# Seven block products for the first feed-forward layer's down projection, and up and down weight slots in three alternating stretches

## The diff under test

The down projection of the first feed-forward layer is no longer one plain product. Output tiles are taken in four pairs q, contraction tiles in ten pairs, and tokens in two halves; each 2 x 2 x 2 block product is made from seven products of 128-blocks in place of eight, with sums of weight blocks and of activation blocks taken beforehand on GpSimd (Winograd's form). The ten pairs are worked in three stretches c of 3, 4 and 3 pairs, which stand behind up groups 16, 32 and 44. Accumulator `x` runs through products 0, 2, 4 and 6 of a pair; ScalarE copies it out after 0, 2 and 4 (`taps`), and VectorE adds taps and accumulators to `h`. Contraction tiles 20 and 21 keep the plain form, at the end of each q of the third stretch (product 7). The weight ring has four slots of hi and lo, eight blocks deep for the down part. Semaphores are renumbered and some merged. The second feed-forward layer is unchanged.

```diff
+UP_FIRST = (16, 32, 44)
+PAIRS = (3, 4, 3)
+PAIRS_BEFORE = (0, 3, 7)
+STEPS = (7, 7, 8)
+F_RING = 4
...
+def down_step(c, q, j=0):
+    return UP_FIRST[c] + 28 * c + STEPS[c] * q + j
...
+    B11, B21, B22, T1_AT, T2_AT, T3_AT, T4_AT = 0, 1, 3, 4, 2, 6, 5
+    A11, A12, A22, S1_AT, S2_AT, S3_AT, S4_AT = 0, 1, 5, 4, 2, 6, 3
+    SUM_ORDER = (S1_AT, S2_AT, S4_AT, S3_AT)
+    PLAIN = 7
+    RAW_BLOCK = {A11: (0, 0), A12: (0, 1), A22: (1, 1)}
+    POOL_LOWS = ((S4_AT, S3_AT), (S4_AT, S3_AT), SUM_ORDER)
...
+    def f_slot(g):
+
+        r = g % F_RING
+        return (w_hi[:, r, :], w_lo[:, r, :]) if r < 2 else (more_hi[:, r - 2, :], more_lo[:, r - 2, :])
+
+    def f_block(c, j):
+
+        at = 4 * P * (j % 2)
+        n = PAIRS[c] * P if j < PLAIN else 4 * P
+        return [v[:, at:at + n].rearrange("p (k m) -> p k m", m=P) for v in f_slot(j // 2)]
...
+    def accumulators(c, q):
+
+        a = down_at(c, q) + 2
+        b = a + 2 if (c, q) == (2, 3) else a + 1
+        return [psum[:, 2 * (a % 3) + n, 0:HALF] for n in range(2)] + [psum[:, 2 * (b % 3) + n, 0:HALF] for n in range(2)]
...
+        def ffn0_down(c, q):
+            at = down_at(c, q)
+            n = pairs_done(c, q)
+            x, y, z, v = accumulators(c, q)
+
+            def three(out, w, k, hi, lo, start=False, stop=False):
+                mm(out, w[0][:, k, :], hi, start=start, stop=False, skip_group_check=True)
+                mm(out, w[0][:, k, :], lo, start=False, stop=False, skip_group_check=True)
+                return mm(out, w[1][:, k, :], hi, start=False, stop=stop, skip_group_check=True)
+
+            def product(j, out, start, stop):
+                if j in POOL_LOWS[c]:
+                    pe.wait_ge(S["w_split_p"], lows_p(c, q, j))
+                else:
+                    pe.wait_ge(S["w_split_d"], lows_d(c, q, j))
+                w = f_block(c, j)
+                for k in range(PAIRS[c]):
+                    if q == 0 and j == 0:
+                        pe.wait_ge(S["p_lo_done"], 7 * (PAIRS_BEFORE[c] + k + 1))
+                    last = three(out, w, k, p_hi[:, k, j, :], p_lo[:, k, j, :], start and k == 0, stop and k == PAIRS[c] - 1)
+                last.then_inc(S["f_step"], 1)
+
+            accumulator_free(at)
+            product(0, x, True, False)
+            product(1, y, True, c < 2)
+            pe.wait_ge(S["d_tap"], 3 * n + 1)
+            product(2, x, False, False)
+            accumulator_free(at + (2 if (c, q) == (2, 3) else 1))
+            product(3, z, True, c < 2)
+            pe.wait_ge(S["d_tap"], 3 * n + 2)
+            product(4, x, False, False)
+            product(5, v, True, c < 2)
+            pe.wait_ge(S["d_tap"], 3 * n + 3)
+            product(6, x, False, c < 2)
+            if c < 2:
+                return
+            pe.wait_ge(S["w_split_d"], lows_d(c, q, PLAIN))
+            w = f_block(c, PLAIN)
+            for out, i, a in ((y, 0, 0), (v, 1, 0), (z, 0, 1), (x, 1, 1)):
+                if out is x:
+                    pe.wait_ge(S["d_added"], added(n, X_READ))
+                t = slice(a * HALF, (a + 1) * HALF)
+                for k in range(2):
+                    if q == 0:
+                        pe.wait_ge(S["a_ready"], k + 1)
+                    last = three(out, w, 2 * i + k, plain_tile(p_hi, 20 + k)[:, t], plain_tile(p_lo, 20 + k)[:, t], stop=k == 1)
+            last.then_inc(S["f_step"], 1)
+
+        def ffn0():
+            for g in range(N_UP):
+                if g in UP_FIRST:
+                    for q in range(4):
+                        ffn0_down(UP_FIRST.index(g), q)
+                ffn0_up(g)
+            for q in range(4):
+                ffn0_down(2, q)
...
+        def first_of_pair(p):
+
+            a = v_c[:, 1, :]
+            pool.wait_ge(S["prod_done"], 2 * p + 1)
+            if p:
+                pool.wait_ge(S["p_lo_done"], 7 * p)
+            g.tensor_tensor(x_sum[:, 0, :], a[:, HALF:T2], a[:, 0:HALF], ALU.subtract).then_inc(S["x_sum"], 1)
+            rest(p, B11, a[:, 0:HALF], 1)
+
+        def rest(p, j, src, n):
+            at = p - PAIRS_BEFORE[sum(b <= p for b in PAIRS_BEFORE) - 1]
+            pool.wait_ge(S["a_hi_done"], 7 * p + n)
+            g.tensor_tensor(p_lo[:, at, j, :], src, p_hi[:, at, j, :].bitcast(F32), ALU.subtract).then_inc(S["p_lo_done"], 1)
+
+        def second_of_pair(p):
+
+            a, b = v_c[:, 1, :], v_c[:, 3, :]
+            pool.wait_ge(S["prod_done"], 2 * p + 2)
+            g.tensor_tensor(x_sum[:, 2, :], b[:, HALF:T2], a[:, HALF:T2], ALU.subtract).then_inc(S["x_sum"], 1)
+            pool.wait_ge(S["x_sum"], 4 * p + 1)
+            g.tensor_tensor(x_sum[:, 1, :], b[:, HALF:T2], x_sum[:, 0, :], ALU.subtract).then_inc(S["x_sum"], 1)
+            pool.wait_ge(S["x_sum"], 4 * p + 3)
+            g.tensor_tensor(x_sum[:, 3, :], b[:, 0:HALF], x_sum[:, 1, :], ALU.subtract).then_inc(S["x_sum"], 1)
+            for n, (j, src) in enumerate(((T1_AT, x_sum[:, 0, :]), (B21, b[:, 0:HALF]), (B22, b[:, HALF:T2]),
+                                          (T3_AT, x_sum[:, 2, :]), (T2_AT, x_sum[:, 1, :]), (T4_AT, x_sum[:, 3, :]))):
+                rest(p, j, src, n + 2)
+
+        def weight_sums(c, q):
+
+            n = pairs_done(c, q)
+            at = down_at(c, q)
+            a11, a12, a21, a22 = (raw_block(c, q, i, j) for i in range(2) for j in range(2))
+            s1, s2, s4, s3 = (sum_block(c, j) for j in SUM_ORDER)
+            pool.wait_ge(*f_raw_loaded(at))
+            pool.wait_ge(*f_raw_loaded(at + 1))
+            if n:
+                e, r = divmod(n - 1, 4)
+                if S1_AT not in POOL_LOWS[e]:
+                    pool.wait_ge(S["w_split_d"], lows_d(e, r, S1_AT))
+                pool.wait_ge(S["w_split_p"], lows_p(e, r, S3_AT))
+            g.tensor_tensor(s1, a21, a22, ALU.add).then_inc(S["f_sum"], 1)
+            pool.wait_ge(S["f_sum"], 4 * n + 1)
+            g.tensor_tensor(s2, s1, a11, ALU.subtract).then_inc(S["f_sum"], 1)
+            pool.wait_ge(S["f_sum"], 4 * n + 2)
+            g.tensor_tensor(s4, a12, s2, ALU.subtract).then_inc(S["f_sum"], 1)
+            g.tensor_tensor(s3, a11, a21, ALU.subtract).then_inc(S["f_sum"], 1)
+
+        def sum_rests(c, q):
+
+            for j in (S2_AT, S4_AT, S1_AT, S3_AT):
+                if j in POOL_LOWS[c]:
+                    hi, lo = f_block(c, j)
+                    pool.wait_ge(S["w_hi_done"], f_high(down_step(c, q, j)))
+                    g.tensor_tensor(lo, sum_block(c, j), hi.bitcast(F32), ALU.subtract).then_inc(S["w_split_p"], 1)
+
+        def ffn0():
+            for c in range(3):
+                pairs = range(PAIRS_BEFORE[c], PAIRS_BEFORE[c] + PAIRS[c])
+                for p in pairs[:-1]:
+                    first_of_pair(p)
+                    second_of_pair(p)
+                weight_sums(c, 0)
+                first_of_pair(pairs[-1])
+                second_of_pair(pairs[-1])
+                sum_rests(c, 0)
+                for q in range(1, 4):
+                    weight_sums(c, q)
+                    sum_rests(c, q)
...
+        def down_high(c, q, j):
+
+            if q:
+                act.wait_ge(S["f_step"], down_step(c, q - 1, j) + 1)
+            else:
+                act.wait_ge(S["f_step"], up_step(UP_FIRST[c] - F_RING + j // 2) + 1)
+            hi = f_block(c, j)[0]
+            if j == PLAIN:
+                A(hi[:, 0:2, :], raw_plain(c, q, 0), ACT.Copy)
+                A(hi[:, 2:4, :], raw_plain(c, q, 1), ACT.Copy).then_inc(S["w_hi_done"], 1)
+                return
+            if j in RAW_BLOCK:
+                act.wait_ge(*f_raw_loaded(down_at(c, q) + RAW_BLOCK[j][0]))
+            else:
+                act.wait_ge(S["f_sum"], 4 * pairs_done(c, q) + SUM_ORDER.index(j) + 1)
+            A(hi, block_source(c, q, j), ACT.Copy).then_inc(S["w_hi_done"], 1)
...
+        def after_down(c, q, j):
+
+            if q < 3:
+                down_high(c, q + 1, j)
+            elif j in (1, 3, 5, 6) and c < 2:
+                up_high(UP_FIRST[c] + (1, 3, 5, 6).index(j))
+            elif j in (1, 3):
+                weight_high(act, S_DSA + j // 2)
+
+        def pair_high(p, j, src):
+            c = sum(b <= p for b in PAIRS_BEFORE) - 1
+            if c:
+                act.wait_ge(S["f_step"], down_step(c - 1, 3, STEPS[c - 1] - 1) + 1)
+            A(p_hi[:, p - PAIRS_BEFORE[c], j, :], src, ACT.Copy).then_inc(S["a_hi_done"], 1)
...
+        def ffn0_down(c, q):
+            n = pairs_done(c, q)
+            x = accumulators(c, q)[0]
+            for j in range(STEPS[c]):
+                if j in (0, 2, 4):
+                    if n >= 2:
+                        act.wait_ge(S["d_added"], added(n - 2, TAPS))
+                    act.wait_ge(S["f_step"], down_step(c, q, j) + 1)
+                    A(taps[:, n % 2, j // 2, :], x, ACT.Copy).then_inc(S["d_tap"], 1)
+                after_down(c, q, j)
+            if c == 2:
+                for k in range(2 * q, 2 * q + 2):
```

(197 more changed lines are left out.)

211 lines of the change are left out of this document (169 added, 42 removed).

## What the kernel has to compute

```python
def conv_ffn(h, w_up, conv_w, conv_b, w_down):
    u = h @ w_up
    T = u.shape[1]
    up = jnp.pad(u, ((0, 0), (CONV_WIDTH - 1, 0), (0, 0)))
    c = conv_b + sum(conv_w[j] * up[:, j:j + T] for j in range(CONV_WIDTH))
    g, val = jnp.split(c, 2, axis=-1)
    return (jax.nn.silu(g) * val) @ w_down
...
# the layer, as it is used: h is the residual stream
h = h + conv_ffn(rms_norm(h, g), w_up, conv_w, conv_b, w_down)
```

## Baseline

| what | value |
|---|---|
| time, median of 3 runs (lowest to highest) | 1818.94 us (1818.83 to 1821.61) |
| span of the profiled execution | 1818.3 us |
| PE busy | 1730.0 us (95%), 14497 matmuls |
| PEld busy | 1558.3 us (86%) |
| DVE busy | 1175.1 us (65%) |
| ACT busy | 632.4 us (35%) |
| POOL busy | 113.7 us (6%), 71 instructions |
| up projection of the first feed-forward layer | about 714 to 959 us in the span |
| its down projection | about 959 to 1086 us |

### Its profile

One profiled execution on the slowest core, in us unless ns is written; L12 is line 12 of the kernel. 1 busy time (PEld: TensorE's weight loads), 2 busy tenths in 40 slices (PEclk: granted clock), 3 DMA queues, 4 the chain that ended last, 5 costly groups with the idle time before them and its releaser, 6 DMA issues.

```text
span 1818.3 us, 33711 instructions
## 1 busy us (share of the span) xinstructions
PE 1730.0 (95%) x14497; PEld 1558.3 (86%) x14497; DVE 1175.1 (65%) x2059; ACT 632.4 (35%) x1094; POOL 113.7 (6%) x71
## 2 busy tenths in 40 slices
PE   7999989978998889999999999999899999999997
PEld 3777779768996589999999999799668999999886
DVE  5237695447556876887774336698885677777334
ACT  3254442242114653222222222322485322222222
POOL 0001012000000000000000003234211000000000
PEclk9999969989999999999999999999899999999999
DMA  7521400032431013322222323334101232223332
GB/s 306 168 81 57 176 2 5 13 105 69 138 110 47 1 36 104 95 89 89 91 93 94 105 94 99 96 113 133 59 2 36 91 96 93 90 89 92 102 105 70
DMA packets 52565, 160.57 MB, mean 88 GB/s; under 512 B 8400, under 2 KB 11472, under 8 KB 52288
## 3 DMA queue, kind: packets, MB, share of 16 engines
q1 hardware_dynamic: 48544, 152.76, 26.1%
q10 hardware_dynamic: 3872, 5.65, 1.2%
HBM read 146.32 MB, written 2.10 MB: 82 GB/s over the span
## 4 chain that ended last, share of the span: by engine, by line
PE 76%; DVE 9%; issue 1%; ACT 1%; ACTq 0%; DVEq 0%
PE banks L603 21%; PE banks L604 20%; PE banks L605 20%; PE banks L2072 3%; PE banks L656 1%; PE banks L669 1%; DVE stat L1376 1%; PE banks L689 1%; PE banks L1831 1%; PE banks L1833 1%; PE banks L1832 1%; PE banks L934 1%; PE banks L732 1%; DVE arena L1386 1%; DVE w_lo L1274 0%
## 5 line engine op out<-in xcount | busy, mean ns | idle before, releaser
L603 PE MATMUL banks<-hn_hi,w_hi 128*128 128x264 f32 (+1 forms) x2272 | 651.0, 287 | 18.5 <-DVE hn_lo L1281 11.7
L604 PE MATMUL banks<-hn_lo,w_hi 128*128 128x264 f32 (+1 forms) x2272 | 644.7, 284 | 0.0
L605 PE MATMUL banks<-hn_hi,w_lo 128*128 128x264 f32 (+1 forms) x2272 | 644.1, 283 | 0.0
L1014 ACT ACTIVATE w_hi<-raw 128x1024 fp32r<-128x1024 f32 x205 | 217.4, 1061 | 808.9 <-PE banks L605 799.9
L603 PEld LDWEIGHTS banks<-hn_hi,w_hi 128*128 128x128 f32 x2272 | 430.0, 189 | 30.7 <-issue 27.0
L604 PEld LDWEIGHTS banks<-hn_lo,w_hi 128*128 128x128 f32 x2272 | 431.1, 190 | 0.1
L605 PEld LDWEIGHTS banks<-hn_hi,w_lo 128*128 128x128 f32 x2272 | 428.7, 189 | 0.0
L1274 DVE TENSOR_TENSOR w_lo<-raw,w_hi 128x1024 fp32r<-128x1024 f32 x175 | 214.2, 1224 | 179.7 <-ACT w_hi L1014 179.7
L603 PE MATMUL banks<-a_hi,w_hi 128*128 128x264 f32 (+1 forms) x506 | 160.4, 317 | 1.6 <-DVE u_in L1550 0.8
L604 PE MATMUL banks<-a_lo,w_hi 128*128 128x264 f32 (+1 forms) x506 | 160.7, 318 | 0.0
L605 PE MATMUL banks<-a_hi,w_lo 128*128 128x264 f32 (+1 forms) x506 | 160.6, 317 | 0.0
(11 more groups left out here) (431 smaller groups left out, 2679.3 us busy)
## 6 DMA issues: line engine op xcount, KB each, us to landing
raw<-in_weights SPq DMA_DIRECT2D x207, 512.0 KB, 3.5
ring<-in_weights SPq DMA_DIRECT2D x50, 512.0 KB, 4.4
arena<-arena SPq DMA_DIRECT2D x80, 66.0 KB, 2.0
arena<-arena ACTq DMA_DIRECT2D x64, 66.0 KB, 2.5
arena<-in_gate_w SPq DMA_DIRECT2D x8, 512.0 KB, 3.5
h<-in_xT SPq DMA_DIRECT2D x2, 1024.0 KB, 6.4
arena<-in_alibi SPq DMA_DIRECT2D x1, 1024.0 KB, 7.8
out_t<-h SPq DMA_DIRECT2D x2, 512.0 KB, 2.9
```

Source lines behind the costliest of these rows:

```text
L603: mm(o, w[0][:, j, :], x[0][:, k, lo:hi], start=first, stop=False)
L604: mm(o, w[0][:, j, :], x[1][:, k, lo:hi], start=False, stop=False)
L605: ins_ = mm(o, w[1][:, j, :], x[0][:, k, lo:hi], start=False, stop=last)
L1014: nc.scalar.activation(split_at(n)[0], raw[:, j % RAW, :], ACT.Copy).then_inc(S["w_hi_done"], 1)
```

## Expected

TensorE, with no idle time and at full granted clock, was taken to bound the down projection. Sum: 1818.9 - 14.5 (fewer matmuls) + 11.1 (tap waits) + 0.5 (small waits) = 1816.0 us, range 1808 to 1825.

## Timing with the edit

Change in run time: +1.2%.

The kernel after takes 1843.03 us (median of 4 runs, 1841.18 to 1843.97), the kernel before 1819.83 us (median of 4 runs on the same chip). The ratio is 1.0123, 95% interval 1.0108 to 1.0137: 23.2 us slower.

A forecast was written before the change was run, and what follows sets the result against it.

The forecast's parts named there:

- 120 matmuls less, 14.5 us: Down projection, twenty contraction tiles: 840 matmuls in place of 960, so 14.5 us less, all of it on the path.
- ScalarE reaches the next pair's first tap only behind the norm tiles, three waits of 3.7 us, 11.1 us: Third stretch: tap ready 5.9 us after product 7, TensorE has 2.2 us of work, so waits 3.7 us, three times.
- GpSimd's sums run beside the matmuls and cost nothing, and VectorE, with some 6.7 us of work in a pair of 7.6 us, tolerates its small lag: Pairs with 3 contraction pairs: GpSimd's six 0.9 us pieces run beside matmuls; VectorE, near its limit, may lag 1-2 us.
- Small waits in the first stretch, 0.5 us: First stretch of the down projection: small waits adding 0.5 us to the forecast time.
- Named as the strongest other side, 1824 us: Semaphore latencies make the chain 7.5 us a pair; overloaded VectorE adds 1 us per first-stretch pair; about 1824 us; slower overall 0.22.

## Afterwards

### Why the prediction was wrong

The forecast was 1816 us, a small gain; the kernel became 23.2 us slower (1819.8 to 1843.0 us). The main cause is GpSimd's new sums and rests: wide GpSimd instructions make VectorE's instructions beside them longer, VectorE falls behind, TensorE waits for it, and its clock is lowered behind the longer waits. With these GpSimd instructions cut to 8 columns, which leaves most of the sums out, the kernel took 1821.0 us, 22.1 us less. The second cause is the program order in the third stretch, 11.9 us: with the norm tiles moved behind the next pair's taps, on ScalarE and VectorE, the kernel took 1831.1 us. With both edits it took 1810.0 us, 9.2 us faster than before.

- **120 matmuls less, 14.5 us: right.** An undisturbed stretch still has 497 matmuls in 60 us. With both causes out, the time fell by 9.2 us while 5.6 us of gaps and lowered clock were left.
- **ScalarE reaches the next pair's first tap only behind the norm tiles, three waits of 3.7 us, 11.1 us: right in mechanism, the size in part by luck.** They were 3.71, 3.71 and 2.83 us, 10.25 us. The chain of the first, in the kernel after:

```profile
1065.60 0.40 ACT L1365 ACTIVATE more_hi<-raw 128x256 fp32r<-128x256 f32 x1
1068.38 0.73 ACT L1322 ACTIVATE hn_hi<-h,cols 128x528 fp32r<-128x528 f32 x1 [2.38 <-DVE h L1982]
...
1070.18 0.63 ACT L1325 ACTIVATE sq<-h 128x528 f32<-128x528 f32 x1
1070.71 0.36 ACT L1426 ACTIVATE taps<-banks 128x264 f32<-128x264 f32 x1
```

  ScalarE rounds the plain block, waits 2.38 us for VectorE's adds, makes the norm tiles, and only then copies the tap; TensorE starts again at 1071.13 us. From the start of the rounding (1065.27 us) to the end of the tap that is 5.8 us, as forecast (5.9), though the steps that the forecast names add up to 5.5 to 6.3 us and not to 5.9. But one of VectorE's two subtractions in the chain took 1.23 us beside GpSimd, against 0.42 us where nothing lengthens it. With GpSimd's sums cut all three waits were 2.83 us, 8.5 us in sum: the first two reached 3.7 us only through a lengthening that the forecast did not have.
- **GpSimd's sums run beside the matmuls and cost nothing, and VectorE, with some 6.7 us of work in a pair of 7.6 us, tolerates its small lag: this step failed.** VectorE was sized by durations of the kernel before, where GpSimd does nothing in this place. (Five rests and nine adds scaled down from those durations make 5.5 us, not 6.7; with the durations that the new forms have when GpSimd is idle, 0.55 and 0.42 us, they make 6.5 us.) In the kernel after the rests of raw weights (384 or 512 elements) had a median of 1.10 us, and the adds from SBUF 1.23 us where GpSimd was busy throughout. From 700 to 1112 us VectorE was busy 345 us, against 300 us with GpSimd cut. Over the whole execution it was busy 1267.0 us, against 1175.1 us before and 1198.4 us with the sums cut and GpSimd kept busy by narrow instructions: of the 92 us more, some 23 us are VectorE's own new work and 69 us are lengthening. GpSimd's pieces of 384 elements, taken as 0.9 us, were 1.07 to 1.36 us in the mean. The Trainium skill's page "SBUF — State Buffer", section "Who interferes with whom", states that VectorE instructions with two SBUF inputs contend with GpSimd instructions that read SBUF, and those with at most one, outside its two-port modes, don't. The trace agrees: convolution step 0.77 to 1.15 us, and 0.70 us kept where an input comes from PSUM.
- **Small waits in the first stretch, 0.5 us: mis-sized.** They were 0.82, 2.25 and 0.88 us there and 0.49 and 2.23 us in the second stretch, and the third stretch, for which only the three norm waits were counted, begins with one of 6.70 us. At that place VectorE's rests and convolution of the last up group ran from 1047.6 to 1054.3 us in pieces of 0.72, 1.24, 1.22, 1.38, 1.38 and 0.71 us, and ScalarE's tap stood behind the rounding of its product. These six pieces are 3.0 us longer in sum than the same forms where nothing lengthens them. With GpSimd cut the wait was 3.68 us, 3.0 us less, and all the waits for VectorE were gone; the sum had no term for the 3.68 us that are left either, and no run with GpSimd cut took them away. With GpSimd's work in place, letting ScalarE take the tap first did not help: TensorE then waited 9.5 us for VectorE itself.
- **The granted clock was left out of the sum: 11.5 us missing.** Behind the waits of 2.23 us and more it was 0.5 for some microseconds (1.1 to 2.9 us lost each time); the two causes carry these losses with them.
- **Named as the strongest other side, 1824 us: right in direction, too small.** It had semaphore latencies lengthen the chain to the tap to 7.5 us and VectorE overloaded in the first stretch by 1 us a pair. The chain stayed at 5.8 us. VectorE was late in all three stretches, mostly where a stretch begins behind the last up groups, by the lengthening and not by its own work.

Was it GpSimd's results being late, and not VectorE's longer instructions? With the sums cut and GpSimd kept busy by instructions of 8 columns (209 us against 219 us in the kernel after), which leave VectorE's times alone, the kernel took 1822.7 us, 1.7 us above the cut sums alone, although ScalarE waited longer for GpSimd there than in the kernel after (58.7 against 34.5 us). So lateness at that load explains 2 of the 22 us or less. It is not harmless at every load: with GpSimd busy 266 us in the same way the kernel took 1853.1 us.

That the other 20 us are the lengthening rests on the trace of the kernel after. From 700 to 1112 us neither TensorE nor VectorE waits for GpSimd there by more than 0.15 us. VectorE works without a pause ahead of the waits for it in the first two stretches, and its instructions are 5.3 and 7.8 us longer there than where nothing lengthens them, which is more than the waits of 3.1 and 2.7 us that end there. And the first wait of the third stretch is 3.0 us longer than with GpSimd cut, as much as VectorE's pieces ahead of it are lengthened. What was not reproduced is the cost by itself: with wide instructions on scratch memory in place of the narrow ones the kernel took 1828.3 us, 5.6 us more, and only 27 of the 69 us of lengthening were back (VectorE busy 1225.0 us over the whole execution). No wait for VectorE came with them; the 5.6 us are lowered clock behind tap waits that hardly changed.

### What to carry to other kernels

Work that is moved to GpSimd does not leave VectorE alone: price each VectorE instruction with two SBUF inputs at the duration that it has while GpSimd is busy, above all where VectorE is already 80% busy. When a block product makes an accumulator wait for copies, follow each in-order engine to the copy and see what stands ahead of it. And add to each forecast wait of TensorE the lowered clock that may come behind it, here 1.1 to 2.9 us for a wait of 2.2 to 6.7 us.

### What the runs showed of the hardware that was not expected

- VectorE and GpSimd can go in step: in the kernel after, at the start of the first stretch, three VectorE instructions of 0.7 to 0.8 us took 1.3 to 1.4 us and each ended 0.56 to 0.57 us behind the end of a GpSimd instruction.
- GpSimd memsets held one VectorE instruction until they were over. In the kernel with GpSimd cut, the tensor-scalar step of 0.55 us took 7.64 us: it began in the last 0.2 us of one memset and ended 0.3 us behind two more, of 6.28 and 0.99 us, while a subtraction with two SBUF inputs kept its 1.21 us beside a memset of 1.82 us:

```profile
724.82 1.21 DVE L1951 TENSOR_TENSOR more_lo<-raw,more_hi 128x1024 fp32r<-128x1024 f32 x1
725.95 7.64 DVE L2078 TENSOR_SCALAR v_c<-v_in,cols 128x528 f32<-128x528 f32 x1
```

```profile
724.34 1.82 POOL L1268 MEMSET w_sum<- 128x2048 f32 x1 [297.94 <-DVE v_c L2084]
726.09 6.28 POOL L1269 MEMSET p_lo<- 128x7392 f32 x1
732.31 0.99 POOL L1270 MEMSET x_sum<- 128x1056 f32 x1
```

  The section "Who interferes with whom" of the Trainium skill's page "SBUF — State Buffer" states that a VectorE instruction with two SBUF inputs contends with a GpSimd instruction that reads SBUF and not with one that only writes it, and the 1.21 us agree. It also states that a tensor-scalar can enter a two-port mode, and that in such a mode whichever of the two engines issues later is blocked for the whole of the other's instruction. The 7.64 us agree in kind, but the block lasted over more than one GpSimd instruction, and the trace does not show in which mode the step ran.
- GpSimd instructions of 8 columns, 0.32 us each and 484 of them, left VectorE's convolution step at 0.77 us (longest 0.773 us).
- The length of a wait alone did not decide whether the clock fell. In the kernel after, a wait of 2.25 us was followed by a granted clock of 0.60 over 4 us; with GpSimd cut, three waits of 2.83 us were followed by matmuls at the full clock (27 or 28 in 3.4 to 3.5 us).
